# Gated linear attention: the output product with tokens on partitions, and its norm by row sums

## The diff under test

`output(h)` turns its operands around: for each half t of the tokens, the scores (forward and backward added by VectorE beforehand) are stationary against v with 256 columns, and the q chunks, 64 wide, are stationary against the states with 256 columns, the two chunks of a half going to partitions 0 to 63 and 64 to 127 of one bank. ScalarE copies each half and sums its squares by rows as it squares them; one root over 8 columns and one reciprocal follow. VectorE makes eight diagonals of the identity scaled by them, and `onorm` multiplies each 128 x 128 block of the output with its diagonal, which turns and scales it. VectorE then multiplies by the norm's weight and the gate in one instruction per block. `onorm` stands after the unit mb1 instead of mb0, and the projection gla waits for the activations by head.

```diff
--- before.py
+++ after.py
@@ -54,7 +54,7 @@
     rows2 crest turn2 hx10 s0 hx11 decay hx12 kturn hx13 rows3 rest turn3
     uturn hx00 uspec0 hx01 uspec1 hx02 hx03 rows4 turn4 att inverse
     og0 update0 og1 output0 og2 update1 og3 rows5 output1 turn5
-    ma0 update2 ma1 output2 ma2 update3 ma3 output3 mb0 onorm mb1 mb2 mb3
+    ma0 update2 ma1 output2 ma2 update3 ma3 output3 mb0 mb1 onorm mb2 mb3
 """.split()
 PROJ = [r for r in ROUNDS if not r.startswith("ada")]
 FAR = 1000.0
@@ -206,8 +206,10 @@
         kupx = region(13).rearrange("p (t d c) -> p t d c", t=TT, d=2)
         qd = region(11).rearrange("p (d h t) -> p d h t", d=2, h=HEADS)
         ki = region(12).rearrange("p (d h t) -> p d h t", d=2, h=HEADS)
-        sqo = region(12).rearrange("p (m t) -> p m t", m=8)
-        rso = region(11)[:, 0:1024].rearrange("p (h t) -> p h t", h=HEADS)
+        otok = region(12).rearrange("p (h t v) -> p h t v", h=HEADS, t=TT)
+        spread_rms = region(11)[:, 0:1024].rearrange("p (h t n) -> p h t n", h=HEADS, t=TT)
+        square_of = rstd[:, 0:DV]
+        rms_o = rstd[:, DV:DV + 2 * HEADS]
         att = region(14).rearrange("p (h n) -> p h n", h=HEADS)
         tmp = region(14).rearrange("p (n c) -> p n c", n=4)
 
@@ -339,7 +341,7 @@
             for c in range(7, 11):
                 sp.wait_ge(sem("unit_done"), 4 * 15 + c - 6)
                 chunk(0, c, place(0, c))
-            sp.wait_ge(sem("act_ready"), 1)
+            sp.wait_ge(sem("act_ready"), HEADS)
             for c in range(3):
                 chunk(0, c, place(0, c))
             chunk(1, 5, place(1, 5))
@@ -652,41 +654,36 @@
             def output(h):
 
                 pe.wait_ge(sem("state_ready"), 2 * h + 2)
-                for v in range(2):
-                    dst = half(5 + 2 * v, 1)
-                    vs = slice(v * P, v * P + P)
-                    for t in range(TT):
-                        for d in range(2):
-                            mm(dst[:, t * P:t * P + P], vx[:, t, h * DV + v * P:h * DV + v * P + P],
-                               att[:, h, (2 * t + d) * P:(2 * t + d) * P + P],
-                               start=(t == 0 and d == 0), stop=False, skip_group_check=True)
+                for t in range(TT):
+                    dst = half(5 + 2 * t, 1)
+                    mm(dst, att[:, h, 2 * t * P:2 * t * P + P], vx[:, t, h * DV:h * DV + DV],
+                       start=True, stop=False, skip_group_check=True)
                     for d in range(2):
-                        for c in range(4):
+                        for c in (2 * t, 2 * t + 1):
                             if d == 0:
-                                st = s0[:, h, 0, vs] if c == 0 else sst[h % 2][:, 0, c - 1, vs]
+                                st = s0[:, h, 0, :] if c == 0 else sst[h % 2][:, 0, c - 1, :]
                             else:
-                                st = s0[:, h, 1, vs] if c == 3 else sst[h % 2][:, 1, c, vs]
-                            last = mm(dst[:, c * CHUNK:c * CHUNK + CHUNK], st,
-                                      qd[:, d, h, c * CHUNK:c * CHUNK + CHUNK], start=False,
-                                      stop=(d == 1 and c == 3), skip_group_check=True)
+                                st = s0[:, h, 1, :] if c == 3 else sst[h % 2][:, 1, c, :]
+                            r = CHUNK * (c % 2)
+                            last = mm(dst[r:r + CHUNK, :], qd[:, d, h, c * CHUNK:c * CHUNK + CHUNK], st,
+                                      start=False, stop=(d == 1), skip_group_check=True)
                     last.then_inc(sem("o_mm"), 1)
 
             def onorm():
 
-                pe.wait_ge(sem("o_read"), 16)
                 for h in range(HEADS):
+                    pe.wait_ge(sem("onorm_ready"), h + 1)
                     for v in range(2):
-                        last = mm(half(4 + h // 2, h % 2), ones, sqo[:, 2 * h + v, :], start=(v == 0),
-                                  stop=(v == 1))
-                    if h % 2:
-                        last.then_inc(sem("onorm_mm"), 1)
+                        for t in range(TT):
+                            last = mm(half(4 + h, v)[:, t * P:t * P + P], otok[:, h, t, v * P:v * P + P],
+                                      spread_rms[:, h, t, :], start=True, stop=True)
+                    last.then_inc(sem("onorm_mm"), 1)
 
             run_middle(dict(gate=gate, crest=crest, s0=initial, decay=decay, kturn=kturn, rest=rest,
                             uturn=uturn, uspec=uspec, att=scores, inverse=inverse, update=update,
                             output=output, onorm=onorm, rows=rows, turn=turn),
                        lambda name, j: projection(name, hxx, units=[j]))
-            pe.wait_ge(sem("act_ready"), 1)
-            projection("gla", act)
+            projection("gla", act, arriving=lambda k: (sem("act_ready"), k // 2 + 1))
             pe.wait_ge(sem("z_ready"), 1)
             projection("hyo", uT)
             projection("out", sma, units=range(3), arriving=lambda k: (sem("evac_hyo"), k // 2 + 1))
@@ -711,7 +708,6 @@
 
             pe.wait_ge(sem("router_loaded"), 32)
             pe.wait_ge(sem("evac_out"), 1)
-            pe.wait_ge(sem("onorm_read"), 2)
             for k in range(4):
                 part(k)
                 turn_tokens(k)
@@ -1010,16 +1006,17 @@
 
             def output(h):
 
-                for v in range(2):
-                    ac.wait_ge(sem("o_mm"), 2 * h + v + 1)
-                    act_fn(act[:, 2 * h + v, :], half(5 + 2 * v, 1), ACT.Copy).then_inc(sem("o_read"), 1)
-                    act_fn(sqo[:, 2 * h + v, :], half(5 + 2 * v, 1), ACT.Square).then_inc(sem("o_read"), 1)
-
-            def onorm():
-                for n in range(2):
-                    ac.wait_ge(sem("onorm_mm"), n + 1)
-                    act_fn(rso[:, 2 * n:2 * n + 2, :].rearrange("p h t -> p (h t)"), bank[4 + n][:, :],
-                           ACT.Sqrt, scale=1.0 / DV, bias=eps).then_inc(sem("onorm_read"), 1)
+                for t in range(TT):
+                    n = 2 * h + t
+                    ac.wait_ge(sem("o_mm"), n + 1)
+                    act_fn(otok[:, h, t, :], half(5 + 2 * t, 1), ACT.Copy).then_inc(sem("o_read"), 1)
+                    if n:
+                        ac.wait_ge(sem("o_read"), 2 * n)
+                    act_fn(square_of, half(5 + 2 * t, 1), ACT.Square,
+                           accum_out=rms_o[:, n:n + 1]).then_inc(sem("o_read"), 1)
+                if h == HEADS - 1:
+                    ac.wait_ge(sem("o_read"), 16)
+                    act_fn(rms_o, rms_o, ACT.Sqrt, scale=1.0 / DV, bias=eps).then_inc(sem("onorm_read"), 1)
 
             convs = {"hv": (0, uT), "hx1": (8, x1c), "hx0": (16, x0T)}
 
@@ -1043,9 +1040,9 @@
                            ACT.Sigmoid).then_inc(sem("og_sig" if name == "og" else f"evac_{name}"), 1)
 
             run_middle(dict(gate=gate, crest=crest, s0=initial, decay=decay, kturn=kturn, rest=rest,
-                            uturn=uturn, uspec=uspec, output=output, onorm=onorm, rows=rows), unit)
-
-            ac.wait_ge(sem("act_ready"), 1)
+                            uturn=uturn, uspec=uspec, output=output, rows=rows), unit)
+
+            ac.wait_ge(sem("act_ready"), HEADS)
             for q in range(3):
                 ac.dma_start(bupsb[32 * q:32 * q + 32, :], bup).then_inc(sem("bup_loaded"), 16)
 
@@ -1332,6 +1329,11 @@
                     ve.wait_ge(sem("att_mm"), h + 1)
                     ve.copy_predicated(att[:, h, :], C("mask").bitcast(U32),
                                        bank[4 + h][:, :]).then_inc(sem("att_ready"), 1)
+                ve.wait_ge(sem("att_ready"), HEADS)
+                both = att.rearrange("p h (t d n) -> p h t d n", t=TT, d=2)
+                for t in range(TT):
+                    ins = ve.tensor_tensor(both[:, :, t, 0, :], both[:, :, t, 0, :], both[:, :, t, 1, :], ALU.add)
+                link(ins)
 
             def inverse():
 
@@ -1364,23 +1366,31 @@
                     if n < 2:
                         link(ins)
 
+            def output(h):
+
+                if h < HEADS - 1:
+                    return
+                ve.wait_ge(sem("onorm_read"), 1)
+                link(ve.reciprocal(rms_o, rms_o))
+                for h in range(HEADS):
+                    for t in range(TT):
+                        n = 2 * h + t
+                        ins = ve.tensor_scalar(spread_rms[:, h, t, :], ident, rms_o[:, n:n + 1], None, ALU.mult)
+                    ins.then_inc(sem("onorm_ready"), 1)
+
             def onorm():
-                for n in range(2):
-                    ve.wait_ge(sem("onorm_read"), n + 1)
-                    dst = rso[:, 2 * n:2 * n + 2, :]
-                    ins = ve.reciprocal(dst, dst)
-                link(ins)
-                for m in range(8):
-                    ins = ve.scalar_tensor_tensor(out=act[:, m, :], in0=act[:, m, :],
```

(13 more changed lines are left out.)

## The computation

```python
att = jnp.where(mask, jnp.einsum('bhnid,bhnjd->bhnij', q_dec, k_inv), 0.0)
o_intra = jnp.einsum('bhnij,bhnjv->bhniv', att, v)
# per chunk of 64 tokens, in either direction:
o_c = jnp.einsum('bhcd,bhdv->bhcv', q_c, s)
s = dec_c[..., None] * s + upd_c
# o = o_intra + o_inter, forward plus backward scan, 4 heads, dk 128, dv 256
o = rms_norm(o, lp["gla_norm"])        # over the 256 values of one head
branch_a = (o * jax.nn.silu(og)) @ lp["w_gla_out"]
```

## The kernel as it stood

| | |
|---|---|
| median of 3 runs | 1499.74 us |
| profiled execution, its own time | 1498.74 us |
| span of its profile | 1496.9 us |
| TensorE products busy | 1309.1 us, 87% |
| TensorE weight loads busy | 706.4 us, 47% |
| VectorE busy | 370.3 us, 25% |
| ScalarE busy | 263.5 us, 18% |
| DMA moved | 482.49 MB, mean 322 GB/s |
| chain that ended last | PE 58%, DMA 16%, SP queue 12%, VectorE 7% |

### Profiler output for the unedited kernel

One profiled execution on the slowest core, in us unless ns is written; L12 is line 12 of the kernel. 1 busy time (PEld: TensorE's weight loads), 2 busy tenths in 40 slices (PEclk: granted clock), 3 DMA queues, 4 the chain that ended last, 5 costly groups with the idle time before them and its releaser, 6 DMA issues.

```text
span 1496.9 us, 29695 instructions
## 1 busy us (share of the span) xinstructions
PE 1309.1 (87%) x11412; PEld 706.4 (47%) x11413; DVE 370.3 (25%) x983; ACT 263.5 (18%) x461; POOL 24.6 (2%) x17
## 2 busy tenths in 40 slices
PE   7999999999999999999999987978888879777775
PEld 3788787888888533343434432322323223221212
DVE  5400234821312322222221221211212112111113
ACT  3000932111200221212111111111111111110011
POOL 1000000000030000000000000000000000000000
PEclk9999999999999899999999998988889889896878
DMA  9721345534356576959999999999999999999996
GB/s 355 303 88 59 139 169 206 192 127 183 113 196 267 209 330 272 408 232 423 395 414 398 421 423 421 422 422 422 422 420 421 421 422 422 421 422 422 422 422 248
DMA packets 68790, 482.49 MB, mean 322 GB/s; under 512 B 7660, under 2 KB 9037, under 8 KB 10734
## 3 DMA queue, kind: packets, MB, share of 16 engines
q1 hardware_dynamic: 68236, 480.32, 79.2%
q10 hardware_dynamic: 386, 1.32, 0.3%
q0 software_dynamic: 128, 0.26, 0.1%
HBM read 480.82 MB, written 1.05 MB: 322 GB/s over the span
## 4 chain that ended last, share of the span: by engine, by line
PE 58%; DMA 16%; SPq 12%; DVE 7%; issue 4%; ACT 3%; DVEq 0%; ACTq 0%
DMA mem<-in_wexp 16%; PE bank L418 15%; PE bank L825 15%; SPq L332 11%; PE bank L848 9%; PE bank L428 5%; PE bank L784 3%; PE bank L834 1%; DVE mem L1550 1%; DVE mem L1554 1%; PE bank L669 1%; DVE mem L1545 1%; PE bank L820 1%; PE bank L436 1%; PE bank L855 1%
## 5 line engine op out<-in xcount | busy, mean ns | idle before, releaser
L825 PE MATMUL bank<-mem 128*32 128x512 f32 x3264 | 427.6, 660 | 79.4 <-DMA mem<-in_wexp 79.4
L418 PE MATMUL bank<-mem 128*128 128x256 f32 x1280 | 280.9, 380 | 1.7 <-DVE mem L1215 1.7
L825 PEld LDWEIGHTS bank<-mem 128*32 128x32 f32 x3264 | 99.3, 114 | 360.4 <-DMA mem<-in_wexp 194.8
L418 PEld LDWEIGHTS bank<-mem 128*128 128x128 f32 x1280 | 242.0, 190 | 38.1 <-issue 6.1
L848 PE MATMUL bank<-mem 128*32 128x256 f32 x3264 | 198.7, 382 | 6.7 <-DMA mem<-in_wexp 6.4
L1544 DVE TENSOR_SCALAR mem<-bank 128x256 f32<-128x256 f32 x51 | 21.6, 424 | 503.1 <-PE bank L825 503.1
L848 PEld LDWEIGHTS bank<-mem 128*32 128x32 f32 x3264 | 95.9, 109 | 87.6 <-issue 26.2
L1096 ACT ACTIVATE mem<-mem 128x256 f32<-128x256 f32 x51 | 21.2, 416 | 477.0 <-DVE mem L1544 477.0
L1096 ACT ACT_TABLE_LOAD x51 | 65.4, 1283 | 44.4 <-issue 44.0
L784 PE MATMUL bank<-mem 32*128 32x256 f32 x832 | 59.6, 399 | 12.8 <-ACT mem L1103 10.1
L428 PE MATMUL bank<-mem 128*128 128x256 f32 x320 | 69.7, 379 | 0.0
(11 more groups left out here) (279 smaller groups left out, 826.9 us busy)
## 6 DMA issues: line engine op xcount, KB each, us to landing
mem<-in_wexp SPq DMA_DIRECT2D x384, 1024.0 KB, 25.7
mem<-in_wmix SPq DMA_DIRECT2D x68, 1024.0 KB, 6.1
mem<-in_xt SPq DMA_DIRECT2D x4, 512.0 KB, 7.1
mem<-in_window SPq DMA_DIRECT2D x1, 1024.0 KB, 12.1
out_t<-mem SPq DMA_DIRECT2D x8, 128.0 KB, 1.8
mem<-in_cons SPq DMA_DIRECT2D x1, 882.0 KB, 4.9
mem<-in_bup ACTq DMA_DIRECT2D x3, 256.0 KB, 7.1
mem<-in_hw SPq DMA_DIRECT2D x1, 512.0 KB, 10.7
```

The costliest lines, as they stand in the source:

```text
L418: last = mm(half(j, m), w[:, k, m * P:m * P + P], rhs[:, k, :], start=(k == 0), stop=(k == KT - 1))
L825: last = mm(bank[0][32 * q:32 * q + 32, :], xe[:, k % 2, k // 2, :], w[:, q * 512:q * 512 + 512], start=False, stop=(k == KT - 1))
```

## Measured

The kernel needs nearly the same time, 0.47% less.

| | before | after |
|---|---|---|
| median, 5 runs each | 1499.56 us (1499.13 to 1500.06) | 1491.87 us (1491.28 to 1494.40) |
| ratio after to before | | 0.9953, 95% interval 0.9939 to 0.9968 |
| profiled execution, its own time | 1498.74 us | 1491.28 us |
| its span | 1496.9 us | 1489.5 us |
| TensorE products busy | 1309.1 us | 1300.9 us |

A forecast was written before the change was run, and what follows sets the result against it. The prediction took TensorE's execution to bound the 300 to 490 us stretch, with DMA binding from about 800 us. Its sum, 1499.7 - 10.5 + 0.35 = 1489.6, with some pair fill gave 1490 us, range 1487 to 1496.

The forecast's parts named there:

- What bounds the kernel there: TensorE: Between 300 and 490 us TensorE never idles at full granted clock, so time there is what TensorE executes.
- The gain passes whole to the end, since DMA still has holes behind it: DMA engines have holes between 560 and 700 us, so a shift ahead of them should pass whole to the end.
- The old 64-column products cost twice their columns: In the old head output, 64-column products cost 0.216 us each, twice their columns' cost; weight loads set their pace.
- The new 64-wide products run two at a time: In a head's output, adjacent pairs in different column groups overlap, at 0.44 us a pair, 1.78 us per head.
- The slower outcome that the prediction named: 64-wide products don't overlap and expose weight loads: 0.76 us a product, 7.6 us a head, near 1509; slower 0.04.
- A head at 2.7 us: One head's new output: 0.89 + 1.78 = 2.7 us instead of 5.3, a gain of 2.6 us.
- the gain of 10.5 us: Output of the attention: 2.6 us gained per head, 10.5 us over four heads.
- the prediction's sum of 1489.6: Whole kernel: 1499.7 - 10.5 + 0.35 = 1489.6 us, before some fill of the pairs.
- The forecast of 1490: Whole kernel: the sum of 1489.6 with some fill of the pairs added, 1490 us.
- a filling of the pairs: Some fill of the paired 64-wide products, added to the sum of 1489.6 to give 1490 us.
- The norm loses 0.35 us: Norm goes from 8 products of 256 columns, 3.45 us, to 16 of 128 at about 0.24, 3.8 us.
- Root, reciprocal, diagonals, gate and the additions stay off TensorE's path: Root to diagonals fit in two merge-gate units (14 us), gate product in two more; additions use VectorE's idle time.

## Looking back

### Why the prediction was right, and which term was too large

The main cause of the 7.7 us is TensorE's own time in the output of the attention. One head's output went from 5.30 to 3.08 us in the chain of waits (5.50 and 3.28 for the head behind the modulation rows), over four heads from 21.4 to 12.5 us. Against these 8.9 us stand the work right behind each output, 0.14 to 0.15 us longer (a unit takes 7.10 instead of 6.96 us), 0.6 us in four places, and the norm's products, 3.57 instead of 3.45 us. That leaves 8.2 us. In the traced execution of the changed kernel the stage began 0.4 us later, and was as late already at 48 us, ahead of all changed code; at the router it was 7.8 us ahead.

- *What bounds the kernel there: TensorE.* Right. With only the two directions of the scores added on VectorE, the kernel took 1496.06 us against 1499.24; with only the operands turned, 1495.71. TensorE's time fell by 0.90 and 1.36 us a head in these two, times four 3.6 and 5.4 us. The first measured 3.2 us, the second 3.5 us. The second has to its debit 0.7 us for the longer norm and the longer units behind each head; in its trace the output steps also began 1.2 us late, after a stretch at the lower clock level (granted 0.50 from 48.6 to 52.0 us) ahead of all changed code, and from the last unit of the projection out to the end the traces differ by themselves, 1004.8 to 1006.2 us.
- *The gain passes whole to the end, since DMA still has holes behind it.* Right. From the last unit of the projection out to the end there are 1004.9 us before and 1005.3 us after, although DMA is full at 422 GB/s from 800 us on. By the DMA records each amount of data from 200 MB on, which is from 812 us on, is in 7.0 to 7.2 us earlier: what begins earlier ahead of the holes makes the full stretch begin earlier.
- *The old 64-column products cost twice their columns.* Right: 16 records in 1.73 us are 0.108 us each for 64 columns of moving data, where the projection's pace (0.216 us a record of 256 columns) gives 0.054. That the weight loads set this pace is argued and was not tested by a run of its own, but it fits the trace: 16 loads of 128 columns span 1.87 us with the last one's 0.192, so they start 0.112 us apart. A fixed price of each record is ruled out, as 64 records with weights 32 wide, in four column groups, took 3.59 us, 0.056 each. The Trainium skill, "TensorE: Matmul & The Clock Gate", section "LDWEIGHTS (loading the stationary operand)", gives a weight load as its columns divided by 1.2, in nanoseconds, 107 for 128 columns. The spacing of the loads in this trace comes within 5% of it, the length of a single load's record, 192 ns, does not.
- *The new 64-wide products run two at a time.* Right, and this is what makes the turn pay. With all eight state products of a head on partitions 0 to 63 they took 3.60 us, in adjacent pairs on both halves 1.88 us. The old form took 3.46 us, so without the overlap the turn would have lost time in this part. The slower outcome that the prediction named, 0.76 us a product, did not come: alone a product took 0.45 us.
- *A head at 2.7 us.* This is the term that was mis-sized: "0.89 + 1.78 = 2.7 us per head" counts only columns, and it came to 3.08 to 3.28 us, 1.8 us too little over four heads; so the gain of 10.5 us that rested on it was too large, and 8.9 us came. What was left out is the change between 128-wide and 64-wide weights, four times a head. Each pauses the weight loads for 0.33 to 0.39 us. With the score products put together, two changes a head instead of four, the same products took 2.74 us and the kernel 1490.49 us. A change thus costs about 0.17 us, and the last of each head shows in the unit behind it. The hint was in the trace of the kernel before: the units behind the 64-row products of the state updates took 7.10 us there, those behind 128-wide work 6.91. The Trainium skill, "TensorEngine Tiling (Array Packing)", section "Key Properties", says that a change of tiling mode drains the engine; the pauses and the 0.17 us fit that, though no row of these traces shows the draining itself. The two things left out, 1.8 us in the heads and 0.6 us behind them, less the 0.2 us by which the norm was priced too high, lead from the prediction's sum of 1489.6 to 1491.8 us. The forecast of 1490 came nearer by luck: it had 0.4 us added for a filling of the pairs, and what took the time was the change of width.
- *The norm loses 0.35 us.* It lost 0.12 us: 16 products of 128 columns took 3.57 us, 0.22 each and not 0.24. The price of 0.24 matches the old score products of the same size (four in 0.95 us), which stood between the 64-column ones.
- *Root, reciprocal, diagonals, gate and the additions stay off TensorE's path.* Right. The diagonals were ready 9.5 us ahead of their use; the additions, 1.29 us of VectorE, ran beside products that took 7.41 us with and without them.

### What to carry to other kernels

Before turning a product around, price it in TensorE's own units: moving columns, weight loads, and what can stand beside it in the array. Here eight products with 64-wide weights took 1.88 us with neighbours in program order in different column groups, 2.79 us with four in one group and then four in the other, and 3.60 us all in one group, against 3.46 us for the form that they replaced; so place neighbours in different groups. Products of equal width should stand together, as each change of width was 0.17 us here. Look first for work that can be added up before TensorE sees it: two additions, 1.29 us of VectorE beside TensorE's work, gave about two fifths of this gain.

### What the runs showed of the hardware

- The order in the program need not be alternating to get some overlap: with four products in one column group and then four in the other, the eight took 2.79 us, between 1.88 in pairs and 3.60 in one group. The starts of the records fit two chains of one record every 0.216 us, the second beginning 0.92 us behind the first: in that reading the second group's first product started before the first group's third and fourth were through. The trace does not name the product of a record, and how far ahead the engine looks was not tried.
- A weight load of 64 columns stands in the trace with 137 ns and one of 128 columns with 190 to 192 ns, although loads of 128 columns started 112 ns apart (16 in 1.87 us). The record of one load is no measure of how many can be done.
